# A second early block of weights for the second lap, and 8 MB transfers in two more laps of a streamed mixture of experts

## The chip, the core and the metric

The kernel runs on one core of one Trainium2 chip. The metric is the time of one execution on the device, in microseconds (us); lower is better. TensorE does the matmuls, VectorE, ScalarE and GpSimd the work around them, and SyncE (SP) issues nearly all transfers from the chip's memory into SBUF.

## What is computed

Two layers work on 256 tokens of width 1024 in float32. The first has stick-breaking attention, the second sliding-window attention with sinks; each is followed by a hierarchical mixture of 32 experts (4 groups of 8), of which each token uses two. Cut to the part that matters here:

```python
def hierarchical_moe(x, w_group, b_group, w_router, b_router, w_gate, w_up, w_down):
    ...   # combine: each token's weights for the two chosen experts of its best group, else 0
    for g in range(N_GROUPS):
        h = jax.nn.silu(jnp.einsum('td,edf->tef', xt, w_gate[g])) * jnp.einsum('td,edf->tef', xt, w_up[g])
        y = y + jnp.einsum('tef,efd->td', h * combine[:, g, :, None], w_down[g])
    return y.reshape(B, S, D)
```

An expert has three matrices of 1024 by 512, 6 MB together, so a layer's 32 experts are 192 MB and the program has to read some 430 MB.

## The kernel before

The weights stream through `ring`, a buffer of 12 slots of 2 MB (128 partitions by 4096 floats). An expert takes three places: two for gate and up (first and second half of the 1024 inputs) and one for down. A **lap** is four experts, 12 places, once round the ring; a layer has eight laps, numbered 0 to 7 (`NQ` is 8). `MOE_AT[layer]` names the slot of each place. Places 0, 1 and 2 belong to the lap's first expert, 3, 4 and 5 to the second, 6, 7 and 8 to the third, 9, 10 and 11 to the fourth.

**TensorE** goes through a lap in this order (`quad`): it gathers the tokens (L1515), and for each expert computes gate and up (L1532; a half of an expert is 32 records, the whole 64), adds the expert before into the sums (`combine`, L1502), and computes down (L1596, 32 records). `combine` of expert e-1 stands behind the second gate-and-up half of expert e. Before the second and fourth expert it transposes shares (L1562), and around the fourth expert it runs matmuls whose result nobody uses (L1311). Nothing in this order depends on how the transfers are cut.

**SP** issues the transfers, in an order written out by hand. Before a transfer it waits until the places that it overwrites have been read in the lap before. GpSimd tells it that through one counter, `freed`, which GpSimd raises place after place as TensorE passes (`free_quad`, L725). How a lap is cut differs:

- Lap 0 and lap 7 by `load_quad` and `LOADS`: places 0 and 1 alone, (2, 3), (4, 5), (6, 7) as pairs of 4 MB, then 8, 9, 10 and 11 alone, the last one in three pieces.
- Lap 1 by `load_second`: place 0 in three pieces, place 1 in two, 2 and 3 alone, then as `LOADS`. The first piece of place 0 (512 KB, L623) goes into `ahead`, half of the tile `xT`, while its slot is still being read, and VectorE copies it over later (L1157).
- Laps 2 to 6 by `load_few` and `LOADS_FEW`: three transfers of 8 MB, places 0 to 3, 4 to 7, 8 to 11. Their landing raises `many_landed`; SP waits for that (`tell`, L579) and raises the `landed` counters on which TensorE waits. So SP issues places 0 to 3, is told of the lap before's 8 to 11, issues 4 to 7, is told of 0 to 3, issues 8 to 11, is told of 4 to 7.

All transfers from SP share one queue, and are served in the order of issue. `oT` holds the attention's output until its projection has been read (`wo_psum`), and then, in its upper half, the scratch of the routing (`tiny`).

Of the kernel before, what the change touches and what calls it, by code (L numbers as in the profile page):

```python
# [28 lines left out]
P = 128  # L29
SEQ, D = 256, 1024  # L30
# [65 lines left out]
LOADS_FEW = [(0, 4), (4, 4), (8, 4)]  # L96


LOADS_SECOND = [(0, 1), (1, 1), (2, 1), (3, 1)] + LOADS[3:]


def loads_of(lap):
    return LOADS_FEW if lap in LAPS_FEW else LOADS_SECOND if lap == 1 else LOADS


def score_half(m, a):
# [129 lines left out]
def build(nc, x, first_in_, small_in, w_a, w_moe0, w_b, w_moe1, final_norm, out):  # L236
    w_moe = (w_moe0, w_moe1)
    ctx = ExitStack()
    with ctx:
# [3 lines left out]
        def sem(name):  # L243
            return ctx.enter_context(nc.semaphore(name))
# [97 lines left out]
        oh = tiny(2 * T * EXP).rearrange("p (r t n) -> p r t n", r=2, t=T)  # L342
        among = tiny(T * EXP).rearrange("p (t n) -> p t n", t=T)
        e2 = tiny(T)
        w12 = tiny(2 * T).rearrange("p (r t) -> p r t", r=2)
        thr = tiny(8)
# [27 lines left out]
        gu_third = sem("gu_third")  # L374
        second_in = [sem(f"second_in{l}") for l in range(2)]
        ahead_in = [sem(f"ahead_in{l}") for l in range(2)]
        ahead_copied = [sem(f"ahead_copied{l}") for l in range(2)]
        freed = sem("freed")
        x_in = [sem(f"x_in{t}") for t in range(T)]
# [90 lines left out]
        def slot(b):  # L470
            return ring[:, b, :]
# [61 lines left out]
        def _(sp_):  # L533
# [26 lines left out]
            def load_layer(layer, before):  # L560
# [22 lines left out]
                        sp_.sem_inc(half_landed, 16)  # L583
                        sp_.sem_inc(most_landed, 16)

                def load_few(g, its, count, last_told):

                    issue_many(g, its, 0, 4)
                    if last_told is not None:
                        tell(8, last_told)  # L590
# [3 lines left out]
                    tell(4, count)  # L594

                def laps(r):
# [5 lines left out]
                    seen = sp_.snap(r * (16 * len(LAPS_FEW)))  # L602
                    load_quad(0, at(0), False)
                    load_second(1, at(1), sp_.snap(r * 80 + 80), sp_.snap(r + 1))
                    first = LAPS_FEW[0]
                    load_few(first, at(first), seen + 16, None)
                    with nc.Fori(0, len(LAPS_FEW) - 1, engines=[sp_.engine]) as i:
                        g, count = sp_.snap(i + (first + 1)), sp_.snap(seen + i * 16)
                        load_few(g, at(g), count + 32, count + 16)
                    after = LAPS_FEW[-1] + 1  # L610
                    load_quad(after, at(after), True, sp_.snap(seen + 16 * len(LAPS_FEW)))
                    for g in range(after + 1, NQ):
                        load_quad(g, at(g), True)

                def load_second(g, its, second, copied):

                    half = SLOT // 2
                    place = [slot(MOE_AT[layer][s]) for s in range(4)]
                    src = [source(g, s, 1) for s in range(4)]
                    taken = its * SLOTS_QUAD + layer * RING  # L620
                    block = SLOT // 4
                    sp_.wait_ge(half_psum, T * (layer + 1))
# [3 lines left out]
                    sp_.wait_ge(freed, taken + 1)  # L626
# [3 lines left out]
                    sp_.wait_ge(freed, taken + 2)  # L630
                    sp_.dma_start(place[1][:, half:], src[1][:, half:]).then_inc(second_in[layer], 16)
                    for s in (2, 3):
                        sp_.wait_ge(freed, taken + (s + 1))
                        sp_.dma_start(place[s], src[s]).then_inc(second_in[layer], 16)
                    for s, n in LOADS_SECOND[4:]:
                        b = MOE_AT[layer][s]
                        sp_.wait_ge(freed, taken + (s + n))
                        if s == SLOTS_QUAD - 1:
                            last = source(g, s, n)
                            m, r = slice(half, 3 * SLOT // 4), slice(3 * SLOT // 4, SLOT)  # L640
                            sp_.dma_start(slot(b)[:, 0:half], last[:, 0:half]).then_inc(half_landed, 16)
                            sp_.dma_start(slot(b)[:, m], last[:, m]).then_inc(most_landed, 16)
                            sp_.dma_start(slot(b)[:, r], last[:, r]).then_inc(landed[b], 16)
                        else:
                            sp_.dma_start(ring[:, b:b + n, :].rearrange("p b n -> p (b n)"), source(g, s, n)
                                          ).then_inc(landed[b], 16)
                        if s == 4:

                            sp_.wait_ge(second_in[layer], second)
                            for told in (1, 2):  # L650
                                sp_.sem_inc(landed[MOE_AT[layer][told]], 16)
# [3 lines left out]
                def load_quad(g, its, early, last_told=None):  # L655
                    for s, n in LOADS:
                        src = source(g, s, n)
                        b, r = MOE_AT[layer][s], slice(0, SLOT)
                        if s == 2 and last_told is not None:
                            tell(8, last_told)  # L660
                        if s == 0:

                            r = slice(SLOT // 2, SLOT)
                            if early:
                                sp_.wait_ge(gu_first, its)
                            else:
                                sp_.wait_ge(freed, its * SLOTS_QUAD + (layer * RING + 1))
                            sp_.dma_start(slot(b)[:, 0:SLOT // 2], src[:, 0:SLOT // 2]).then_inc(first_landed, 16)
                        sp_.wait_ge(freed, its * SLOTS_QUAD + (layer * RING + s + n))
                        if n == 2:  # L670
                            sp_.dma_start(ring[:, b:b + n, :].rearrange("p b n -> p (b n)"), src
                                          ).then_inc(landed[b], 16)
                            continue
                        if s == SLOTS_QUAD - 1:

                            m, r = slice(SLOT // 2, 3 * SLOT // 4), slice(3 * SLOT // 4, SLOT)
                            sp_.dma_start(slot(b)[:, 0:SLOT // 2], src[:, 0:SLOT // 2]).then_inc(half_landed, 16)
                            sp_.dma_start(slot(b)[:, m], src[:, m]).then_inc(most_landed, 16)
                        sp_.dma_start(slot(b)[:, r], src[:, r]).then_inc(landed[b], 16)

                return passes(sp_, layer, before, load_quad, None, laps)

# [19 lines left out]
        def _(pool):  # L702
# [24 lines left out]
            def free_experts(layer, before):  # L727
                pool.wait_ge(counted, layer + 1)
                nc.gpsimd.tensor_copy(npass[:, layer:layer + 1], cnt[:, 1:2]).then_inc(routed, 1)

                def free_quad(g, it, lit):
                    for e in range(QUAD):
                        for done in (gu_half, gu_psum, y_psum):
                            free(done, it * QUAD + (e + 1))

                return passes(pool, layer, before, free_quad)

            norm(0)
            free(v_psum, 4)
# [1025 lines left out]
```

## Time and profile before

| | us |
|---|---|
| median of 3 runs (lowest, highest) | 1083.83 (1083.39, 1084.42) |
| the profiled execution's own time | 1084.96 |
| its span, from first to last instruction | 1082.1 |
| TensorE busy in the span | 855.5 (79%) |
| moved | 433.85 MB, mean 401 GB/s |

The profile is of one execution. The page has, among other parts, the span in 40 slices of 27.05 us with the busy share of each engine in tenths, and the chain of work that ended last, followed back from the last instruction. In the rows PE is TensorE, SPq is SP's instruction sequencer, DVE is VectorE and POOL is GpSimd. PEclk is the clock granted to TensorE as a share of the full 2.4 GHz, so that 0.5 is its other level, 1.2 GHz. DMA is the share of the core's 16 DMA engines that were busy.

### The profile page before, as it was taken

The page shows a single profiled execution, that of the slowest core. Times are in us where ns is not written, and L with a number is a line of the kernel's source. Part 1 is how long each engine was busy: PE and PEld are TensorE (multiplying, and loading weights), DVE is VectorE, ACT ScalarE, POOL GpSimd, SP SyncE. Part 2 cuts the span into 40 slices and gives each one's busy share as a digit, 9 for nine tenths or more (in the row PEclk, how much of TensorE's full clock was granted, in tenths as well). Part 3 has the DMA queues.
Part 4 walks back from the last instruction along what each step waited for, and adds up shares of the span by engine and source line. Part 5 has one row for each costly group of instructions (what it writes and reads, how often), then busy time and mean ns, then how long its engine had stood idle before and what let it go on. Part 6 is the DMA issues. An engine that isn't in the chain of part 4 may idle for free.

```text
span 1082.1 us, 23111 instructions
## 1 busy us (share of the span) xinstructions
PE 855.5 (79%) x10032; PEld 518.9 (48%) x10032; DVE 162.9 (15%) x510; ACT 212.4 (20%) x489; POOL 16.3 (2%) x39
## 2 busy tenths in 40 slices
PE   9999999965867766666879999996584857766686
PEld 4787465633534443434545546653252534433343
DVE  1334230100000000000113613110010000100001
ACT  1122131220211112020212513212020201111021
POOL 0000000000000000000001000000000000000000
PEclk9999999988888888887999999998797988888898
DMA  9981679999999999999999967999999999999997
GB/s 382 427 385 65 253 293 433 441 438 429 431 429 434 446 429 431 431 434 420 432 423 428 430 245 298 427 437 443 434 431 426 436 441 434 431 429 436 420 427 296
DMA packets 19465, 433.85 MB, mean 401 GB/s; under 512 B 2160, under 2 KB 2416, under 8 KB 6000
## 3 DMA queue, kind: packets, MB, share of 16 engines
q1 hardware_dynamic: 19440, 433.51, 94.1%
q8 instruction: 17, 0.28, 0.1%
q14 instruction: 8, 0.07, 0.0%
HBM read 432.45 MB, written 1.05 MB: 401 GB/s over the span
## 4 chain that ended last, share of the span: by engine, by line
DMA 63%; PE 33%; DVE 2%; issue 1%; ACT 0%; SPq 0%; DVEq 0%; ACTq 0%; POOLq 0%
DMA ring<-in_w_moe 63%; PE ps L1386 5%; PE ps L1370 5%; PE ps L1532 5%; PE ps L1596 3%; PE ps L1338 3%; PE ps L1620 3%; PE ps L1515 2%; PE ps L1502 1%; PE ps L1311 1%; PE ps L1562 1%; PE ps L1692 1%; PE ps L1435 1%; PE ps L1423 1%; PE ps L1318 1%
## 5 line engine op out<-in xcount | busy, mean ns | idle before, releaser
L1532 PE MATMUL ps<-ring,xT 128*32 128x256 f32 x4096 | 268.6, 407 | 99.5 <-SPq L579 61.6
L1532 PEld LDWEIGHTS ps<-ring,xT 128*32 128x32 f32 x4096 | 128.8, 116 | 207.1 <-SPq L579 66.4
L1596 PE MATMUL ps<-ring,hT 128*32 128x256 f32 x2048 | 141.2, 421 | 103.9 <-SPq L579 85.7
L1596 PEld LDWEIGHTS ps<-ring,hT 128*32 128x32 f32 x2048 | 66.6, 119 | 170.4 <-issue 114.4
L1173 DVE TENSOR_TENSOR sil<-sil,ps 128x128 f32<-128x128 f32 x64 | 18.4, 288 | 570.2 <-ACT sil L875 570.2
L1515 PE MATMUL ps<-oT,h 128*128 128x128 f32 x512 | 79.5, 294 | 1.1 <-DVE oT L1144 0.7
L1502 PE MATMUL ps<-oT 32*128 32x256 f32 x1024 | 73.3, 400 | 8.1 <-ACT oT L878 8.1
L878 ACT ACTIVATE oT<-ps 128x256 f32<-128x256 f32 x64 | 24.5, 383 | 278.5 <-PE ps L1596 278.5
L1515 PEld LDWEIGHTS ps<-oT,h 128*128 128x128 f32 x512 | 64.1, 193 | 27.0 <-issue 19.4
L875 ACT ACTIVATE sil<-ps 128x128 f32<-128x128 f32 x64 | 17.7, 277 | 287.4 <-PE ps L1532 287.4
L866 ACT ACTIVATE xT<-ps,par 128x128 f32<-128x128 f32 x128 | 47.0, 367 | 102.4 <-PE ps L1515 98.6
L1502 PEld LDWEIGHTS ps<-oT 32*128 32x128 f32 x1024 | 46.3, 184 | 37.8 <-issue 20.7
L1370 PE MATMUL ps<-ring,oT 128*128 128x512 f32 x128 | 56.9, 597 | 0.4 <-DVE oT L1247 0.4
L1386 PE MATMUL ps<-xT,ring 128*128 128x256 f32 x256 | 56.9, 381 | 0.0
L1386 PEld LDWEIGHTS ps<-xT,ring 128*128 128x128 f32 x256 | 48.2, 190 | 7.7 <-issue 1.5
L1311 PE MATMUL ps<-par 128*128 128x256 f32 x192 | 50.0, 397 | 0.0
L1135 DVE TENSOR_TENSOR oT<-par,rank 128x128 f32<-128x128 f32 x68 | 16.1, 277 | 177.1 <-PE ps L1515 177.1
L1311 PEld LDWEIGHTS ps<-par 128*128 128x128 f32 x192 | 33.9, 189 | 13.0 <-issue 9.8
L1370 PEld LDWEIGHTS ps<-ring,oT 128*128 128x128 f32 x128 | 23.7, 190 | 28.5 <-issue 28.5
L1562 PEld LDWEIGHTS ps<-par,oT 128*32 128x32 f32 x1024 | 33.1, 120 | 7.7 <-issue 4.0
L1562 PE MATMUL ps<-par,oT 128*32 128x128 f32 x1024 | 36.7, 286 | 0.0
L1338 PE MATMUL ps<-ring,oT 128*128 128x512 f32 x64 | 29.0, 612 | 0.2 <-DVE oT L983 0.2
(142 smaller groups left out, 460.2 us busy)
## 6 DMA issues: line engine op xcount, KB each, us to landing
ring<-in_w_moe SPq DMA_DIRECT2D x16, 4096.0 KB, 19.1
ring<-in_w_moe SPq DMA_DIRECT2D x26, 2048.0 KB, 24.8
ring<-in_w_moe SPq DMA_DIRECT2D x20, 1024.0 KB, 18.7
ring<-in_w_a SPq DMA_DIRECT2D x7, 2048.0 KB, 20.2
ring<-in_w_b SPq DMA_DIRECT2D x4, 2048.0 KB, 35.2
ring<-in_w_moe SPq DMA_DIRECT2D x14, 512.0 KB, 28.3
ring<-in_first SPq DMA_DIRECT2D x1, 1536.0 KB, 9.1
h<-in_x SPq DMA_DIRECT2D x2, 512.0 KB, 14.6
```

Of the source, the lines that this page charges most:

```text
L866: nc.scalar.activation(xg[:, k, :], ps[:, B_XG[k % 2], 0:QUAD * CAP], ACT.Copy, scale=gain[:, gi, k:k + 1]).then_inc(xg_done, 1)
L878: nc.scalar.activation(yq, ps[:, B_Y, 0:D // 4], ACT.Copy).then_inc(y_act, 1)
L1311: MM(ps[:, bank, 2 * P:4 * P], ident, par[:, 0:2 * P], start=True, stop=True)
L1338: return MM(ps[:, 4 + 2 * half + t, :], xTa[:, k, P * t:P * (t + 1)], wv, start=k == 0, stop=k == KD - 1)
L1370: last = MM(ps[:, WO_BANKS[layer][i], :], oT[:, m, P * t:P * (t + 1)], w[:, m, :], start=m == 0, stop=m == KD - 1)
L1386: last = MM(ps[:, j, 0:SEQ], w[:, k, c0:c0 + P], xT[:, k, :], start=k == 0, stop=k == KD - 1)
L1502: last = MM(acc[:, t, c, :], selT[r, e % 2, t, :], yq[r, :], start=False, stop=False, skip_group_check=True)
L1515: last = MM(ps[:, B_XG[k % 2], 0:QUAD * CAP], h[:, t, P * k:P * (k + 1)], selg[:, t, :], start=t == 0, stop=t == T - 1)
L1532: last = MM(ps[CAP * j:CAP * (j + 1), B_GU, 0:2 * P].rearrange("p (u f) -> p u f", u=2), xg[:, kk, CAP * e:CAP * (e + 1)], w[:, k, :, P * ...
L1562: last = MM(ps[CAP * c:CAP * (c + 1), B_SEL, at:at + P], selg[:, t, CAP * (e0 + x):CAP * (e0 + x + 1)], ident, start=True, stop=True, skip ...
L1596: last = MM(ps[CAP * c:CAP * (c + 1), B_Y, 0:256], hT[:, b, CAP * j:CAP * (j + 1)], w[:, j, 256 * c:256 * (c + 1)], start=j == 0, stop=j = ...
L1620: last = MM(ps[:, 6 + i % 2, :], xT[:, k, P * t:P * (t + 1)], w[:, k, :], start=k == 0, stop=k == KD - 1)
```

## The change

Four things are changed.

1. `further`, a second early block: the first quarter (512 KB) of lap 1's place 3 is loaded into the upper half of `oT` as soon as `wo_psum` says that the output projection is done. GpSimd copies it into its slot, once the second expert's first half of lap 0 has been read, ahead of its loop of `freed`. The routing's scratch moves to the lower half of `xT`, and a few of its tiles beside the tables in `oT`.
2. In `load_second` SP waits for TensorE's own counters (`gu_half`, `gu_psum`, `y_psum`) in place of GpSimd's `freed`, for the places up to 3.
3. Lap 1's places 8 to 11 become one transfer of 8 MB.
4. Lap 7's places 0 to 3 and 4 to 7 become 8 MB transfers as in laps 2 to 6 (`load_last`); places 8 to 11 stay single, with place 11 in three pieces.

```diff
-LOADS_SECOND = [(0, 1), (1, 1), (2, 1), (3, 1)] + LOADS[3:]
+LOADS_SECOND = [(0, 1), (1, 1), (2, 1), (3, 1), (4, 2), (6, 2), (8, 4)]
+LOADS_LAST = LOADS_FEW[:2] + LOADS[5:]
...
-        tiny = cutter(flat_o[:, D:2 * D], D)
+        tiny = cutter(xT[:, 0:KD // 2, :].rearrange("p k n -> p (k n)"), D)
...
+        further = flat_o[:, D:2 * D]
...
+                def load_last(g, its, count):
+
+                    issue_many(g, its, 0, 4)
+                    tell(8, count)
+                    issue_many(g, its, 4, 4)
+                    tell(0, count)
+                    for s, n in LOADS_LAST[2:]:
+                        sp_.wait_ge(freed, its * SLOTS_QUAD + (layer * RING + s + 1))
+                        load_place(g, s)
+                    tell(4, count)
...
+                    sp_.wait_ge(wo_psum, 4 * (layer + 1))
+                    sp_.dma_start(further, src[3][:, 0:block]).then_inc(further_in[layer], 16)
                     sp_.wait_ge(half_psum, T * (layer + 1))
                     sp_.dma_start(ahead, src[0][:, 0:block]).then_inc(ahead_in[layer], 16)
...
-                    for s in (2, 3):
-                        sp_.wait_ge(freed, taken + (s + 1))
-                        sp_.dma_start(place[s], src[s]).then_inc(second_in[layer], 16)
+                    sp_.wait_ge(y_psum, read)
+                    sp_.dma_start(place[2], src[2]).then_inc(second_in[layer], 16)
+                    sp_.wait_ge(gu_half, read_next)
+                    sp_.dma_start(place[3][:, block:], src[3][:, block:]).then_inc(second_in[layer], 16)
                     for s, n in LOADS_SECOND[4:]:
+                        if n == 4:
+                            issue_many(g, its, s, n)
+                            continue
...
+                def begin(r):
+
+                    landed_now, read_now = pool.snap(r * 16 + 16), pool.snap((r * NQ + before) * QUAD + 2)
+                    pool.wait_ge(further_in[layer], landed_now)
+                    pool.wait_ge(gu_half, read_now)
+                    pool.sem_inc(fourth_read, 1)
+                    nc.gpsimd.tensor_copy(slot(MOE_AT[layer][3])[:, 0:SLOT // 4], further
+                                          ).then_inc(further_copied[layer], 1)
```

**SP, lap 1 of the first layer.** These rows are SP's instructions from the early block to place 3; a DMA row gives partitions by floats, and in brackets the counters waited for. Before:

```order
L623 DMA xT<-in_w_moe 128x1024 [waits half_psum]
L624 REGISTER_ALU
L625 DMA ring<-in_w_moe 128x1024 [waits gu_first]
L626 ISA
L627 DMA ring<-in_w_moe 128x2048 [waits freed]
L629 DMA ring<-in_w_moe 128x2048 [waits gu_third]
L630 REGISTER_ALU
L631 DMA ring<-in_w_moe 128x2048 [waits freed]
L633 REGISTER_ALU
L634 DMA ring<-in_w_moe 128x4096 [waits freed]
L633 REGISTER_ALU
L634 DMA ring<-in_w_moe 128x4096 [waits freed]
```

In the changed kernel the same stretch of SP reads:

```order
L648 DMA oT<-in_w_moe 128x1024 [waits wo_psum]
L650 DMA xT<-in_w_moe 128x1024 [waits half_psum]
L651 REGISTER_ALU
L652 DMA ring<-in_w_moe 128x1024 [waits gu_first]
L653 ISA
L654 DMA ring<-in_w_moe 128x2048 [waits gu_half]
L656 DMA ring<-in_w_moe 128x2048 [waits gu_third]
L658 DMA ring<-in_w_moe 128x2048 [waits gu_psum]
L660 DMA ring<-in_w_moe 128x4096 [waits y_psum]
L661 REGISTER_ALU
L662 DMA ring<-in_w_moe 128x3072 [waits gu_half]
```

A transfer of 1024 floats stands first, and the last one has 3072 in place of 4096.

**SP, lap 7 of the first layer.** Here the rows run from the lap's first transfer to the last pair and the first single place. Before:

```order
L668 DMA ring<-in_w_moe 128x2048 [waits gu_first]
L669 ISA
L679 DMA ring<-in_w_moe 128x2048 [waits freed]
L669 REGISTER_ALU
L679 DMA ring<-in_w_moe 128x4096 [waits freed]
L669 REGISTER_ALU [waits many_landed02]
L671 DMA ring<-in_w_moe 128x8192 [waits freed]
L669 REGISTER_ALU
L671 DMA ring<-in_w_moe 128x8192 [waits freed]
L669 REGISTER_ALU
L671 DMA ring<-in_w_moe 128x8192 [waits freed]
```

The changed kernel has, up to the first single place:

```order
L579 DMA ring<-in_w_moe 128x16384 [waits freed]
L584 ISA
L577 REGISTER_ALU [waits many_landed02]
L579 DMA ring<-in_w_moe 128x16384 [waits freed]
L609 REGISTER_ALU [waits many_landed00]
L622 DMA ring<-in_w_moe 128x4096 [waits freed]
```

Six transfers have become two, and TensorE learns of places 4 to 7 by one landing, after which SP raises the counters.

**GpSimd, start of the first layer's experts.** The rows run from the number of passes to the loop that raises `freed`. Before:

```order
L729 CAST npass<-cnt 128x1 [waits counted]
L522 UNCONDITIONAL_BRANCH
L516 UNCONDITIONAL_BRANCH
L516 BRANCH_PREFETCH_HINT
L516 ISA
L724 REGISTER_ALU [waits gu_half,gu_psum,y_psum] x3
```

In the changed kernel:

```order
L743 CAST npass<-cnt 128x1 [waits counted]
L529 UNCONDITIONAL_BRANCH
L529 ISA
L754 ISA [waits further_in0]
L756 COPY ring<-oT 128x1024 [waits gu_half]
L523 UNCONDITIONAL_BRANCH
L523 BRANCH_PREFETCH_HINT
L523 ISA
L738 REGISTER_ALU [waits gu_half,gu_psum,y_psum] x3
```

The copy and its two waits stand ahead of the whole loop.

## Rows read from the trace of the kernel before

**Rows 1.** The page: GB/s in 40 slices, and the chain by engine.

```profile
GB/s 382 427 385 65 253 293 433 441 438 429 431 429 434 446 429 431 431 434 420 432 423 428 430 245 298 427 437 443 434 431 426 436 441 434 431 429 436 420 427 296
...
DMA 63%; PE 33%; DVE 2%; issue 1%; ACT 0%; SPq 0%; DVEq 0%; ACTq 0%; POOLq 0%
```

**Rows 2.** The chain in order of time: start, length from issue to landing, what.

```profile
200.09 33.57 DMA ring<-in_w_moe
...
466.36 38.24 DMA ring<-in_w_moe
...
520.19 43.16 DMA ring<-in_w_moe
...
1014.77 37.63 DMA ring<-in_w_moe
```

**Rows 3.** SP in order of time, first layer's lap 1: start, length, line, what.

```profile
141.98 0.33 SPq L623 DMA_DIRECT2D xT<-in_w_moe  x1
150.90 0.33 SPq L625 DMA_DIRECT2D ring<-in_w_moe  x1
...
159.80 2.93 SPq L634 DMA_DIRECT2D ring<-in_w_moe  x2
167.13 14.37 SPq L645 DMA_DIRECT2D ring<-in_w_moe  x5
184.16 0.33 SPq L641 DMA_DIRECT2D ring<-in_w_moe  x1
```

**Rows 4.** Busy time by stretch: length, each engine, granted clock, DMA share, GB/s.

```profile
148.00:153.00 5.00, 4.99 (x52) 3.19 (x53) 1.70 (x9) 1.47 (x4) 0.18 (x1) 1.00 0.24 71
...
1052.40:1058.90 6.50, 6.46 (x64) 2.83 (x65) 0.00 (x0) 0.00 (x0) 0.00 (x0) 0.55 1.03 439
...
253.00:504.60 251.60, 170.30 (x2384) 100.44 (x2384) 18.49 (x72) 38.30 (x83) 0.00 (x0) 0.85 1.00 431
```

**Rows 5.** Issue to landing: place 3, pair (6, 7) with place 8, last of 11.

```profile
DMA to landing us min/median/max: 12.7/12.7/12.7
...
L645 SPq DMA_DIRECT2D ring<-in_w_moe x2: 327/343/359, 175.5 to 175.9; - x2
...
DMA to landing us min/median/max: 19.1/21.3/23.5
...
L643 SPq DMA_DIRECT2D ring<-in_w_moe x1: 424/424/424, 185.0 to 185.0; - x1
...
DMA to landing us min/median/max: 29.4/29.4/29.4
```

**Rows 6.** TensorE in order of time after places 4 to 7 land, laps 2 and 6.

```profile
253.09 3.43 PE L1532 MATMUL ps<-ring,xT 128*32 128x256 f32 x32 [4.34 <-SPq L579]
...
485.32 3.37 PE L1532 MATMUL ps<-ring,xT 128*32 128x256 f32 x32 [6.65 <-SPq L579]
...
495.08 1.15 PE L1502 MATMUL ps<-oT 32*128 32x256 f32 x16
```

**Rows 7.** TensorE in order of time, end of lap 7, first layer, then second.

```profile
543.67 4.94 PE L1532 MATMUL ps<-ring,xT 128*32 128x256 f32 x64 [3.79 <-DMA ring<-in_w_moe]
...
558.36 1.93 PE L1532 MATMUL ps<-ring,xT 128*32 128x256 f32 x32 [1.02 <-DMA ring<-in_w_moe]
...
563.40 0.64 PE L1596 MATMUL ps<-ring,hT 128*32 128x256 f32 x8 [0.54 <-DMA ring<-in_w_moe]
...
1052.44 6.53 PE L1532 MATMUL ps<-ring,xT 128*32 128x256 f32 x64 [3.80 <-DMA ring<-in_w_moe]
...
1060.04 1.93 PE L1596 MATMUL ps<-ring,hT 128*32 128x256 f32 x32
...
1070.63 2.18 PE L1596 MATMUL ps<-ring,hT 128*32 128x256 f32 x32
```

**Rows 8.** GpSimd's groups of instructions: shapes, count, busy us, mean ns, idle before.

```profile
L768 POOL TENSOR_TENSOR ring<-ring,oT 128x512 f32<-128x512 f32 x4 | 5.1, 1266 | 29.0 <-DVE oT L1198 29.0
...
L748 POOL CAST counting<-ring 128x128 bf16<-128x128 f32 x1 | 0.3, 293 | 0.0
```

More of the change, by code:

```diff
@@ L594, in load_few, with load_place @@
                     tell(4, count)
+                def load_last(g, its, count):
+                    issue_many(g, its, 0, 4)
+                    tell(8, count)
+                    issue_many(g, its, 4, 4)
[4 more added lines that the diff above has]
+                    tell(4, count)
+                def load_place(g, s):
+                    b, src, half = MOE_AT[layer][s], source(g, s, 1), SLOT // 2
+                    if s == SLOTS_QUAD - 1:
+                        m, r = slice(half, 3 * SLOT // 4), slice(3 * SLOT // 4, SLOT)
+                        sp_.dma_start(slot(b)[:, 0:half], src[:, 0:half]).then_inc(half_landed, 16)
+                        sp_.dma_start(slot(b)[:, m], src[:, m]).then_inc(most_landed, 16)
+                        sp_.dma_start(slot(b)[:, r], src[:, r]).then_inc(landed[b], 16)
+                    else:
+                        sp_.dma_start(slot(b), src).then_inc(landed[b], 16)
                 def laps(r):
@@ L600, in at @@
                         return sp_.snap(lit + before)
-                    seen = sp_.snap(r * (16 * len(LAPS_FEW)))
-                    load_quad(0, at(0), False)
+                    seen = sp_.snap(r * (16 * (len(LAPS_FEW) + 1)))
+                    load_quad(0, at(0))
                     load_second(1, at(1), sp_.snap(r * 80 + 80), sp_.snap(r + 1))
                     first = LAPS_FEW[0]
[L606 to L613, printed above, removed]
+                    with nc.Fori(0, len(LAPS_FEW), engines=[sp_.engine]) as i:
+                        g, count = sp_.snap(i + first), sp_.snap(seen + i * 16)
+                        load_few(g, at(g), count + 16)
+                    load_last(NQ - 1, at(NQ - 1), sp_.snap(seen + 16 * (len(LAPS_FEW) + 1)))
                 def load_second(g, its, second, copied):
@@ L647, in load_second @@
+                        sp_.dma_start(ring[:, b:b + n, :].rearrange("p b n -> p (b n)"), source(g, s, n)
+                                      ).then_inc(landed[b], 16)
                         if s == 4:
                             sp_.wait_ge(second_in[layer], second)
-                            for told in (1, 2):
-                                sp_.sem_inc(landed[MOE_AT[layer][told]], 16)
+                            sp_.sem_inc(landed[MOE_AT[layer][1]], 16)
+                            sp_.wait_ge(further_copied[layer], copied)
+                            sp_.sem_inc(landed[MOE_AT[layer][2]], 16)
@@ L652, in load_second, with load_quad @@
                             sp_.wait_ge(ahead_copied[layer], copied)
                             sp_.sem_inc(first_landed, 16)
-                def load_quad(g, its, early, last_told=None):
+                def load_quad(g, its):
                     for s, n in LOADS:
[L657 to L660, printed above, removed]
+                        b, src = MOE_AT[layer][s], source(g, s, n)
@@ L661, in load_quad @@
                         if s == 0:
[L663 to L667, printed above, removed]
+                            sp_.wait_ge(freed, its * SLOTS_QUAD + (layer * RING + 1))
                             sp_.dma_start(slot(b)[:, 0:SLOT // 2], src[:, 0:SLOT // 2]).then_inc(first_landed, 16)
+                            sp_.dma_start(slot(b)[:, SLOT // 2:], src[:, SLOT // 2:]).then_inc(landed[b], 16)
@@ L669, in load_quad @@
+                            continue
                         sp_.wait_ge(freed, its * SLOTS_QUAD + (layer * RING + s + n))
@@ L672, in load_quad @@
                                           ).then_inc(landed[b], 16)
[L673 to L679, printed above, removed]
+                        else:
+                            load_place(g, s)
                 return passes(sp_, layer, before, load_quad, None, laps)
@@ L734, in free_quad @@
                             free(done, it * QUAD + (e + 1))
-                return passes(pool, layer, before, free_quad)
+                def begin(r):
[5 more added lines that the diff above has]
+                                          ).then_inc(further_copied[layer], 1)
+                return passes(pool, layer, before, free_quad, begin)
             norm(0)
```

32 lines of the change are left out of this document (13 added, 19 removed).

## Prediction

> **What bounds the kernel now.** I read the page first. The bytes moved per slice stand near 430 GB/s except in two places, slices 4 to 6 and slices 24 and 25, and at the end [rows 1]. Those two dips are the attention parts, where the ring is full and TensorE has to pass before anything can be issued. The chain says the same: 63% of it are transfers, 33% TensorE [rows 1]. So each layer has two regimes. From its lap 1 on the transfer queue is the bound; from the end of lap 7 through the next attention TensorE is. Then I read the chain in order of time. Its long pieces are the weight transfers: one lands at 200.09 + 33.57 = 233.66, and one at 466.36 + 38.24 = 504.60 [rows 2]. Between these lie 14 transfers of 8 MB, so one takes 19.35 us, two take 38.7, and the stretch runs at 431 GB/s with DMA share 1.00 [rows 4]. TensorE is busy for only 170 of its 252 us [rows 4]. The third look is at the hand-over: what TensorE still has to do when the last weights land. The last piece of lap 7 lands at 520.19 + 43.16 = 563.35 in the first layer [rows 2], and TensorE takes it at 563.40, after 0.54 us of waiting [rows 7]. In the second layer it arrives there without a wait worth the name: places 6 and 7 land at 1014.77 + 37.63 = 1052.40 [rows 2], and from 1052.44 to 1070.63 + 2.18 = 1072.81 it works through [rows 7]. The two bounds are tied at the end of a layer. That is the fact on which this prediction rests.
>
> **The early block.** Taken out of lap 1's place 3 are 512 KB, at 431 GB/s [rows 4] 1.2 us of queue. They move to the gap between the end of the projection and the first release by TensorE: from 148 to 153 the DMA share is 0.24 of 5 us, so 3.8 us are idle [rows 4], enough for 1.2. The other early block, issued at 141.98, now lands 1.2 us later, still ahead of the issue at 150.90 that waits for TensorE [rows 3]. Behind the shortened place 3 the queue must not run dry. Place 3 is issued at 159.80 + 2.93 - 0.33 = 162.4 and lands 12.7 us later, at 175.1; the pair (4, 5) is issued at 167.13 [rows 3, 5], 8 us ahead, so a landing at 173.9 leaves the cover whole. Gain: 1.2 us per layer.
>
> **GpSimd's copy and SP's waits.** The copy is 128 by 1024. The trace has none like it. Below it stands a copy of 128 by 128 at 0.29 us, and above it two operands of 128 by 512 at 1.27, which doubled gives 2.5 [rows 8]. I take 1.5, between them, since it has one operand. It starts with the release at 162.4, and all of `freed` is queued behind it. The first that SP then needs is that of place 5, for the issue at 167.13 [rows 3]; even 2.5 us end at 164.9. SP asks for the copy's end only with place 3 landed. For places 0 to 3 SP no longer asks GpSimd, which removes a hop of some 0.1 us from issues that have cover. Cost and gain: nothing. If the cover were gone each us of the copy would be one of queue.
>
> **Places 8 to 11 of lap 1 in one transfer.** Before, the pair (6, 7) lands at 175.5 + 19.1 = 194.6 and the last piece of 11 at 185.02 + 29.4 = 214.4 [rows 5]: 19.8 us where a transfer of 8 MB takes 19.35. Gain 0.45. It is issued when place 11 has been read, at 184.16 [rows 3], 9 us before the queue gets to it. Place 8 comes later to TensorE, some 3 us of wait in a lap that has to wait for lap 2's landing at 233.66 anyway, since TensorE is ahead of the queue there.
>
> **Lap 7's first eight places.** Before, they take from 504.60 to 543.6, or 39.0 us, against 38.7 for two of 8 MB: gain 0.3 [rows 2, 7]. SP now passes the news on. In lap 6 the same landing falls at about 504.60 - 19.35 = 485.25 and TensorE starts at 485.32 [rows 2, 6]; cost 0.1. So the landing of places 6 and 7 moves 1.2 + 0.45 + 0.3 - 0.1 = 1.85 us ahead, and that of the last piece as much.
>
> **What this costs.** Places 4 and 5 used to land 10 us ahead of 6 and 7, and TensorE was through with them; it waits 3.8 us for place 6 [rows 7]. Now all four come at once, and behind the landing stand also the second expert's second half, `combine` of the first, and the second expert's down. Laps 2 to 6 show this stretch as it will be. From the landing, 485.32, to the end of the `combine` ahead of the third expert's down, 495.08 + 1.15, are 10.9 us [rows 6]. From the third expert's down to the end of the fourth's are 1060.04 to 1072.81, 12.8 us, less 0.25 for its stretched last record (2.18 against 1.93), 12.5 [rows 7]. Together 23.4 us. Before it was 543.67 to 564.04 and 1052.44 to 1072.81, 20.4 us in both layers [rows 7]; the first of these includes 1.02 and 0.54 us of waits [rows 7] that now vanish. The end moves by 23.4 - 20.4 - 1.85 = +1.15 us, and the last weights, landing at landing + 19.8, are no longer waited for.
>
> **The clock.** TensorE comes out of a wait at the low level: 0.55 of 2.4 GHz is granted in the 6.5 us after 1052.40 [rows 4]. In lap 6 half an expert takes 3.37 us there, in lap 2 3.43, against 1.93 at the high one [rows 6, 7]; that is in the 10.9. But the two whole experts at the place in question took 4.94 and 6.53 [rows 7]: after nearly the same wait the low clock lasted longer in the second, by 1.6 us of work. Before, that was hidden behind the transfers; now it isn't. The bounds are 0 and 1.6 per layer. I take 0.8, as nothing in the rows says which of the two comes.
>
> The Trainium skill (TensorE: Matmul & The Clock Gate, "What's actually happening") says that the gate's activity window is free-running and its effect varies from run to run. The two rows agree in kind; by it the middle is right and single runs would spread by the 1.6 us.
>
> **Sum.** Per layer 1.15 + 0.8 = 1.95 us slower. The first layer's share is passed on whole, as TensorE sets the pace until the second layer's lap 1 [rows 1]. I take the second layer as equal, so +3.9. The profiled execution took 1084.96 us (span 1082.1, 2.9 outside), so it would take 1088.9. It lies 1.1 above the median of 1083.83, which gives **1087.7**. With the clock's bounds: +2.3 to +5.5, or 1086.1 to 1089.3. A measurement of this kernel can tell 0.2%, 2.2 us.
>
> **Rivals.** *The queue gains more and the lag doesn't reach the end (faster).* Per layer the change saves four transfers in lap 7 and five in lap 1, and adds one. If each held the queue for the length of its issue, 0.33 to 0.43 us, take 0.38 [rows 3, 5], eight were 3.0 us. With the early block's 1.2, less 0.1, the landing would move by 4.1 and the end by 3.0 - 4.1 = -1.1 per layer: 1081.6. It decides from a landing 3.0 us earlier. Against it: 39.0 and 38.7 differ by 0.3 for four transfers. Chance 0.12.
> The Trainium skill (DMA: Bandwidth & Descriptors, "Anatomy of one DMA") puts a fixed cost of about 2 us on a transfer; eight would be 16 us per layer, and the time some 1054. The rows have 0.75 for them, since the next transfer is always queued.
>
> *The low end (no change that can be told).* The clock comes back early in both layers and the queue saves 0.2 more per layer: +1.9, 1085.7. For it: lap 2 and lap 6 show the early return, 230 us apart. Chance 0.22.
>
> *The change doesn't reach its aim.* The block's gap is used up, or GpSimd's copy holds `freed` back and the queue runs dry at (4, 5). The 1.2 is lost and a gap added, twice: 1087.7 + 2.4 = 1090.1 or more. It needs a copy over 8 us, against 2.5 at most [rows 8]. Chance 0.08.
>
> **Chances.** Forecast, 1086.1 to 1089.3: 0.58, and the three above. The range leaves out the faster case and most of the worst: 1084.4 to 1089.6. Faster by over 0.2%: 0.12. Within: 0.22. Slower: 0.66.
>
> **What would show it.** The second layer's places 4 to 7 should be followed by 23 to 25 us of TensorE without a wait, and no wait for a transfer should stand in the fourth expert of lap 7; a wait there refutes the lag. The queue from lap 1's place 1 to the landing of lap 7's place 7 should be 1.9 us shorter; transfers of 19.35 us in laps 1 and 7 show the 0.75. The half expert after the landing should take 3.3 to 3.5 us, or be followed by slow records if the clock stays low. A gap in the queue near 171, or near 194, would show that the issues came late. I am wrong if the end is still set by a landing, or if the transfers save much more than their bytes.

## The result, and the profile after

The changed kernel takes 1087.42 us (median of 7 runs, 1086.37 to 1089.33), the kernel before 1084.42 in the same comparison (1083.39 to 1085.84). The ratio is 1.0029, with a 95% interval from 1.0020 to 1.0039: slower by 3.1 us or 0.3%. Forecast were 1087.7 us, and slower.

The profiled execution of the changed kernel has a span of 1085.6 us, against 1082.1. Its page first: the moved bytes in 40 slices of 27.1 us, then the chain by engine.

```profile
GB/s 383 427 381 77 250 319 435 441 439 430 425 435 442 435 427 435 430 442 432 415 425 430 370 245 323 440 447 427 430 435 435 437 427 432 432 444 430 430 418 229
...
DMA 63%; PE 33%; DVE 2%; issue 1%; SPq 0%; ACT 0%; DVEq 0%; ACTq 0%; POOLq 0%
```

Nothing stands out there against [rows 1]: the slices of a layer's middle are as full, and the last one is emptier, 229 GB/s against 296, as TensorE works on for longer after the last weights. The chain in order of time answers [rows 2] (start, length from issue to landing, what):

```profile
200.10 31.29 DMA ring<-in_w_moe
...
464.07 38.22 DMA ring<-in_w_moe
502.75 38.25 DMA ring<-in_w_moe
...
1013.46 38.23 DMA ring<-in_w_moe
```

Lap 2's first transfer lands at 231.39 where it landed at 233.66, so 2.3 us are gained by then. Lap 6's last lands at 502.29 against 504.60, the same 2.3, for transfers of 19.35 us as before. The third row is the transfer of places 4 to 7 of lap 7, which lands at 541.00 where 6 and 7 used to at 543.6. The queue has done what it was asked to. SP's rows in the first layer's lap 1 show how (start, length, line; answering [rows 3]):

```profile
139.41 0.43 SPq L648 DMA_DIRECT2D oT<-in_w_moe  x1
141.87 0.33 SPq L650 DMA_DIRECT2D xT<-in_w_moe  x1
150.76 0.33 SPq L652 DMA_DIRECT2D ring<-in_w_moe  x1
```

The new early block goes out at 139.41, behind the last piece of lap 0, and every issue that waits for TensorE stands where it stood to within 0.2 us. GpSimd's copy has this row (line, kind, count, duration ns min, median and max, first and last start):

```profile
L756 POOL COPY ring<-oT x2: 1037/1040/1042, 162.4 to 672.8; 128x1024 f32<-128x1024 f32 x2
```

Now the end of lap 7, which answers [rows 7]. These are TensorE's rows in order of time, first layer, then second, with the idle time ahead and what ended it in brackets:

```profile
532.52 1.91 PE L1555 MATMUL ps<-ring,xT 128*32 128x256 f32 x32
541.08 3.64 PE L1555 MATMUL ps<-ring,xT 128*32 128x256 f32 x32 [6.65 <-SPq L586]
544.64 1.54 PE L1525 MATMUL ps<-oT 32*128 32x256 f32 x16
...
551.43 1.15 PE L1525 MATMUL ps<-oT 32*128 32x256 f32 x16
...
563.15 1.93 PE L1619 MATMUL ps<-ring,hT 128*32 128x256 f32 x32
...
1051.77 3.64 PE L1555 MATMUL ps<-ring,xT 128*32 128x256 f32 x32 [6.57 <-SPq L586]
1055.34 2.09 PE L1525 MATMUL ps<-oT 32*128 32x256 f32 x16
...
1074.44 1.93 PE L1619 MATMUL ps<-ring,hT 128*32 128x256 f32 x32
```

Before, the last down was cut in two by a wait for the last piece of the weights, and the fourth expert had another one [rows 7]. Both waits are gone: from 541.08 to 565.08 TensorE runs 24.0 us through, and from 1051.77 to 1076.37 it runs 24.6, where both were 20.4. The second half of the second expert's gate and up stands behind the landing now, with what follows it. The clock is seen in the busy times of four short stretches (PEclk is the number behind POOL's):

```profile
541.00:544.70 3.70, 3.62 (x36) 1.41 (x36) 0.00 (x0) 0.00 (x0) 0.00 (x0) 0.50 1.00 425
544.70:548.00 3.30, 3.30 (x55) 2.18 (x56) 0.60 (x2) 0.28 (x1) 0.00 (x0) 0.88 1.05 447
1051.70:1055.30 3.60, 3.54 (x32) 1.38 (x32) 0.00 (x0) 0.00 (x0) 0.00 (x0) 0.50 0.98 419
1055.30:1059.10 3.80, 3.80 (x52) 2.26 (x52) 0.60 (x2) 0.28 (x1) 0.00 (x0) 0.71 1.02 435
```

In both layers the half expert runs wholly at 1.2 GHz after 6.6 us of waiting; in the second layer most of the next 2 us does too.

The account of the span: the `combine` behind the last down begins at 565.59 in the first layer, against 564.54 (its start in the trace of before), +1.05. In the second layer it begins at 1076.88 against 1073.32, +3.56, so the second layer adds 2.5. What follows is unchanged, and the span is 3.5 longer.

### The profile page after: what moved, and what is told of

The parts are those of the page before. It is cut to its first block, busy times and chain, and to the rows that moved or that the text cites. A ratio compares the mean times of both kernels' runs of the same rounds, so it can differ in the third digit from the quotient of the medians.

```text
span 1085.6 us, 23117 instructions
## 1 busy us (share of the span) xinstructions
PE 867.6 (80%) x10032; PEld 524.3 (48%) x10032; DVE 162.9 (15%) x510; ACT 212.6 (20%) x489; POOL 18.4 (2%) x41
## 3 DMA queue, kind: packets, MB, share of 16 engines
HBM read 432.45 MB, written 1.05 MB: 399 GB/s over the span
## 4 chain that ended last, share of the span: by engine, by line
DMA 63%; PE 33%; DVE 2%; issue 1%; SPq 0%; ACT 0%; DVEq 0%; ACTq 0%; POOLq 0%
DMA ring<-in_w_moe 62%; PE ps L1555 6%; PE ps L1409 5%; PE ps L1393 5%; PE ps L1619 3%; PE ps L1643 3%; PE ps L1361 2%; PE ps L1525 2%; PE ps L1538 2%; PE ps L1334 1%; DMA ring<-in_first 1%; PE ps L1715 1%; PE ps L1585 1%; PE ps L1458 1%; PE ps L1446 1%
## 5 line engine op out<-in xcount | busy, mean ns | idle before, releaser
L1619 PE MATMUL ps<-ring,hT 128*32 128x256 f32 x2048 | 144.4, 429 | 100.2 <-SPq L586 82.5
L1555 PEld LDWEIGHTS ps<-ring,xT 128*32 128x32 f32 x4096 | 126.3, 115 | 201.5 <-SPq L586 85.0
L1525 PE MATMUL ps<-oT 32*128 32x256 f32 x1024 | 81.5, 436 | 8.1 <-ACT oT L901 8.1
L901 ACT ACTIVATE oT<-ps 128x256 f32<-128x256 f32 x64 | 24.6, 384 | 285.4 <-PE ps L1619 285.4
L1538 PE MATMUL ps<-oT,h 128*128 128x128 f32 x512 | 78.4, 291 | 1.1 <-DVE oT L1167 0.7
L1525 PEld LDWEIGHTS ps<-oT 32*128 32x128 f32 x1024 | 51.2, 206 | 43.0 <-issue 24.5
L1585 PE MATMUL ps<-par,oT 128*32 128x128 f32 x1024 | 39.5, 301 | 0.0
L1393 PEld LDWEIGHTS ps<-ring,oT 128*128 128x128 f32 x128 | 23.7, 190 | 28.5 <-issue 28.5
## 6 DMA issues: line engine op xcount, KB each, us to landing
ring<-in_w_a SPq DMA_DIRECT2D x7, 2048.0 KB, 20.4
```

The costliest lines, as they stand in the source:

```text
L901: nc.scalar.activation(yq, ps[:, B_Y, 0:D // 4], ACT.Copy).then_inc(y_act, 1)
L1393: last = MM(ps[:, WO_BANKS[layer][i], :], oT[:, m, P * t:P * (t + 1)], w[:, m, :], start=m == 0, stop=m == KD - 1)
L1525: last = MM(acc[:, t, c, :], selT[r, e % 2, t, :], yq[r, :], start=False, stop=False, skip_group_check=True)
L1538: last = MM(ps[:, B_XG[k % 2], 0:QUAD * CAP], h[:, t, P * k:P * (k + 1)], selg[:, t, :], start=t == 0, stop=t == T - 1)
L1555: last = MM(ps[CAP * j:CAP * (j + 1), B_GU, 0:2 * P].rearrange("p (u f) -> p u f", u=2), xg[:, kk, CAP * e:CAP * (e + 1)], w[:, k, :, P * ...
L1585: last = MM(ps[CAP * c:CAP * (c + 1), B_SEL, at:at + P], selg[:, t, CAP * (e0 + x):CAP * (e0 + x + 1)], ident, start=True, stop=True, skip ...
```

## The experiments

Each kernel was compared with the kernel before on one chip, with interleaved runs. The theory is called **lag**: TensorE has more to do behind the landing of places 4 to 7 than it had behind that of 6 and 7. What a run was expected to show by another cause is called the rival. The diffs are against the changed kernel unless the text says otherwise; where one ends in `...`, the rest of its edit only fits SP's routines for the laps, and their counters, to this cut. The first four kernels take the change apart.

**Only the early block.** Laps 1 and 7 are cut as before; the early block and SP's waits on TensorE's counters stay.

```diff
-LOADS_SECOND = [(0, 1), (1, 1), (2, 1), (3, 1), (4, 2), (6, 2), (8, 4)]
-LOADS_LAST = LOADS_FEW[:2] + LOADS[5:]
+LOADS_SECOND = [(0, 1), (1, 1), (2, 1), (3, 1), (4, 2), (6, 2)] + LOADS[5:]
+LOADS_LAST = LOADS
...
```

> Only the early block (with SP's waits on TensorE's own counters) is left of the change; laps 1 and 7 are cut as before. Theory (lag): the slowdown comes from places 4 to 7 of lap 7 landing at once, and the early block by itself is a gain: 512 KB less in the queue, 1.2 us per layer, so about 2.4 us faster than before (ratio 0.998). The queue's landing of places 6 and 7 in lap 7 moves ahead by 1.2 us in each layer, counted from the attention's end. Rival (block): the early block, GpSimd's copy or the moved waits cost the time; then this kernel is 1 to 3 us slower than before.

Measured: 1081.2 us (8 runs), ratio 0.9971, interval 0.9961 to 0.9982. It is faster by 3.1 us, so the early block, with SP's moved waits, isn't the cause of the loss. The 2.4 that its bytes are worth lie within the interval (2.0 to 4.2 us).

**Early block and lap 1, lap 7 as before.**

```diff
-LOADS_LAST = LOADS_FEW[:2] + LOADS[5:]
+LOADS_LAST = LOADS
...
```

> The changed kernel with lap 7 cut as before; early block and the 8 MB transfer of lap 1 stay. Theory (lag): 1.2 + 0.45 us per layer are saved and nothing is paid at the end, so about 3.3 us faster than before (ratio 0.997) and 6 us faster than the changed kernel; TensorE needs 20.4 us from the landing of places 6 and 7 to the end of the last down. Rival (lap 1): the 8 MB transfer of lap 1 makes TensorE late for the rest of the layer; then no gain, or +1 us.

Measured: 1080.65 us (6 runs), ratio 0.9965, interval 0.9953 to 0.9977. That is 3.8 us faster than before, and by the ratios 6.9 faster than the changed kernel. So all of the loss, and more, sits in lap 7. What the 8 MB transfer of lap 1 adds to the early block alone, 0.6 us for both layers, is within the intervals and can't be told from these times.

**Pairs for places 4 to 7 only.** In lap 7, places 0 to 3 are one transfer of 8 MB as in the changed kernel; (4, 5) and (6, 7) are pairs.

```diff
-LOADS_LAST = LOADS_FEW[:2] + LOADS[5:]
+LOADS_LAST = LOADS_FEW[:1] + LOADS[3:]
...
```

> The changed kernel, but in lap 7 places 4 to 7 are two pairs again; places 0 to 3 stay one transfer. Theory (lag): it is the landing of 4 and 5 together with 6 and 7 that costs, so this is as fast as the kernel with the old lap 7: 3.3 to 3.7 us faster than before. Rival (any 8 MB transfer in lap 7 costs, by SP passing the news on or by places 0 to 3 coming late): 0 to 2 us slower than before.

Measured: 1080.33 us (5 runs), ratio 0.9963, interval 0.9949 to 0.9977. One cut, between places 5 and 6, is worth 7 us. TensorE's rows at the end of its lap 7, in both layers:

```profile
541.01 5.35 PE L1561 MATMUL ps<-ring,xT 128*32 128x256 f32 x64 [1.95 <-DMA ring<-in_w_moe]
...
555.70 1.93 PE L1561 MATMUL ps<-ring,xT 128*32 128x256 f32 x32 [0.62 <-DMA ring<-in_w_moe]
...
560.74 0.64 PE L1625 MATMUL ps<-ring,hT 128*32 128x256 f32 x8 [0.54 <-DMA ring<-in_w_moe]
...
1048.54 3.66 PE L1561 MATMUL ps<-ring,xT 128*32 128x256 f32 x64 [1.89 <-DMA ring<-in_w_moe]
...
1068.23 0.64 PE L1625 MATMUL ps<-ring,hT 128*32 128x256 f32 x8 [0.51 <-DMA ring<-in_w_moe]
```

The third expert starts at 541.01, within 0.1 us of where the changed kernel gets its landing, and both waits for single places are back: the end is set by the last weights again, 20.4 us after, at 561.38, and they come 2.7 us sooner than before. The expert takes 5.35 us in the first layer and 3.66 in the second (3.64 at full clock), so the clock was low for part of the first; that cost nothing, since the wait for the last piece is there in both. This version beats both kernels.

**Only lap 7.** Lap 7 as in the changed kernel, no early block, lap 1 cut as before.

```diff
-LOADS_SECOND = [(0, 1), (1, 1), (2, 1), (3, 1), (4, 2), (6, 2), (8, 4)]
+LOADS_SECOND = [(0, 1), (1, 1), (2, 1), (3, 1), (4, 2), (6, 2)] + LOADS[5:]
...
-                    sp_.wait_ge(wo_psum, 4 * (layer + 1))
-                    sp_.dma_start(further, src[3][:, 0:block]).then_inc(further_in[layer], 16)
...
-                    sp_.dma_start(place[3][:, block:], src[3][:, block:]).then_inc(second_in[layer], 16)
+                    sp_.dma_start(place[3], src[3]).then_inc(second_in[layer], 16)
...
-                return passes(pool, layer, before, free_quad, begin)
+                return passes(pool, layer, before, free_quad)
...
```

> Only lap 7 is changed: 8 MB transfers for places 0 to 3 and 4 to 7, no early block, lap 1 cut as before. Theory (lag): the end of each layer comes 23.4 to 24.6 us after the landing in place of 20.4, the landing 0.2 earlier: 2.8 to 4.0 us per layer, 5.6 to 8 us slower than before (ratio 1.005 to 1.007). Rival (the end is still set by the last weights): 0 to 1 us slower.

Measured: 1090.56 us (5 runs), ratio 1.0058, interval 1.0044 to 1.0072: 6.3 us slower. TensorE's rows, the half expert behind the landing and the last down, in both layers:

```profile
543.59 3.64 PE L1559 MATMUL ps<-ring,xT 128*32 128x256 f32 x32 [5.21 <-SPq L586]
...
566.22 1.93 PE L1623 MATMUL ps<-ring,hT 128*32 128x256 f32 x32
...
1057.33 3.64 PE L1559 MATMUL ps<-ring,xT 128*32 128x256 f32 x32 [6.58 <-SPq L586]
...
1079.09 1.93 PE L1623 MATMUL ps<-ring,hT 128*32 128x256 f32 x32
```

543.59 to 568.15 are 24.6 us, and 1057.33 to 1081.02 are 23.7. The landing comes at 543.6, as before. The parts add up: -3.8 from the rest of the change (early block and lap 1) and +6.3 from lap 7 give +2.5, where +3.1 was measured; the difference of 0.6 is within the intervals.

**The cause doubled.** In lap 7 of the changed kernel places 8 to 11 are one transfer too, so that the third expert's down and the whole fourth expert stand behind the last landing.

```diff
-LOADS_LAST = LOADS_FEW[:2] + LOADS[5:]
+LOADS_LAST = LOADS_FEW
...
```

> The cause doubled: in lap 7 of the changed kernel places 8 to 11 are one 8 MB transfer too. Theory (lag): TensorE has the third expert's down and the whole fourth expert behind the last landing, 14.5 us as in lap 6 (504.77 to 519.22 in the trace of before), where before 0.7 us stood behind it; with the landing 2.4 us ahead of before that is 11.5 us per layer, 23 us slower than before (ratio 1.021). Rival (what counts is the number of transfers): at most as slow as the changed kernel, 3 us.

Measured: 1108.62 us (4 runs), ratio 1.0228, interval 1.0212 to 1.0243, or 24.7 us slower, where the theory had 23. With fewer and larger transfers the loss is eight times that of the change. The rows of the third expert's down and of the last down:

```profile
560.69 3.64 PE L1618 MATMUL ps<-ring,hT 128*32 128x256 f32 x32 [7.69 <-SPq L586]
...
574.13 1.93 PE L1618 MATMUL ps<-ring,hT 128*32 128x256 f32 x32
```

From 560.69 to 576.06 are 15.4 us (13.9 in the second layer, where the clock returns sooner), as 14.5 was expected.

**Less work behind the landing, first try.** The unused matmuls around the fourth expert (two groups of three, 1.49 us each) are left out of every lap, in the changed kernel and in the kernel before.

```diff
-WARM_LAST = (3, 3, 0)
+WARM_LAST = (0, 0, 0)
```

> The changed kernel without the two groups of matmuls around the fourth expert whose result nobody uses (three each, 1.49 us a group). Theory (lag): in lap 7 of the changed kernel TensorE works from the landing of places 4 to 7 to the end without a wait, so 3.0 us less work per lap end the layer 3.0 us sooner, up to what the last weights allow (they land 19.8 us after that landing, TensorE ends at 24.0 to 24.6, so up to 3.7 us can be had): 6 us faster than the changed kernel, about 2.5 to 3 us faster than before. Rival (the end is set by the last weights): less than 1 us faster than the changed kernel, or slower if the clock falls without these matmuls.

Measured: 1088.08 us (6 runs), ratio to before 1.0038, interval 1.0025 to 1.0050. It isn't faster than the changed kernel, where the theory had 6 us; by the time alone the rival (the end is set by the last weights) would be right. The trace says otherwise. TensorE's rows from the first layer's landing on:

```profile
541.06 3.55 PE L1555 MATMUL ps<-ring,xT 128*32 128x256 f32 x32 [4.25 <-SPq L586]
...
559.47 1.94 PE L1619 MATMUL ps<-ring,hT 128*32 128x256 f32 x32
...
569.77 2.18 PE L1341 MATMUL ps<-par,h 128*128 128x128 f32 x9 [4.91 <-issue]
```

541.06 to 561.41 are 20.35 us, 3.6 less than 24.0, and the second layer's stretch is 20.3, 4.3 less. That is somewhat more than the 3.0 us of work left out, and down to what the last weights allow. The lag behaved as expected. What took it back stands in the third row: in the middle of the 16 transposes that open the second attention TensorE idles for 4.91 us, and "issue" as the releaser means that it waited for nothing the profile shows. After it the granted clock is 0.50 from 570 to 574 and 0.86 from 574 to 578, where the changed kernel has 1.00 from 569 to 590. SP's issue of the second piece of place 11 of the next layer's lap 0 tells the sum: 652.63 here against 648.80, 3.8 us later, though lap 7 ended 3.7 sooner, so 7.5 us are lost in between. The kernel before without these matmuls has the same stall.

> The kernel before without the same two groups. Theory (lag): before, the end of lap 7 waits for the last weights, so taking work away there gains nothing: 0 to 1 us faster than before, or up to 1 us slower where the clock falls. Rival (TensorE sets the end in the kernel before too): 3 us per layer, 6 us faster.

Measured: 1092.66 us (5 runs), ratio 1.0078, interval 1.0064 to 1.0092: 8.8 us slower by the medians (8.5 by the ratio), which neither the theory nor the rival expected. Its rows:

```profile
558.57 3.35 PE L1532 MATMUL ps<-ring,xT 128*32 128x256 f32 x32 [2.96 <-DMA ring<-in_w_moe]
...
573.04 2.18 PE L1318 MATMUL ps<-par,h 128*128 128x128 f32 x9 [4.66 <-issue]
...
1075.31 1.93 PE L1532 MATMUL ps<-ring,xT 128*32 128x256 f32 x32 [2.96 <-DMA ring<-in_w_moe]
```

Here the matmuls' absence only lengthened a wait for weights (2.96 for 1.02 of [rows 7]) and let the clock fall ahead of the second half of the fourth expert, which made the first layer's end 0.9 us later; in the second layer the half behind the same wait ran at full clock (third row). The stall came on top, after the same seven transposes.

**Less work, the instructions kept.** To tell the stall from the lag, the same matmuls are made 16 columns wide, so that nothing moves in the list of instructions.

```diff
-                    MM(ps[:, bank, 2 * P:4 * P], ident, par[:, 0:2 * P], start=True, stop=True)
+                    MM(ps[:, bank, 2 * P:2 * P + 16], ident, par[:, 0:16], start=True, stop=True)
```

> The changed kernel with the unused matmuls around the fourth expert narrowed from 256 to 16 columns: the same number of instructions at the same places, but some 0.6 us in place of 3.0. In the run that left them out the end of lap 7 came sooner by 3.6 and 4.3 us, and a stall of 4.9 us with no releaser, followed by low clock, appeared in the attention behind the first layer and took it back. Theory (the stall hangs on where the instructions lie): with the count of instructions kept it is gone, lap 7 ends 3 us sooner per layer, and the kernel is 5 to 7 us faster than the changed one, 2 to 4 faster than before (ratio 0.996 to 0.998). Rival (the stall comes from TensorE's lower activity): it is there again, and the time equals the changed kernel's.

Measured: 1084.69 us (11 runs), ratio to before 1.0005, interval 0.9996 to 1.0014. The stall is gone, and by the ratios the kernel is 2.6 us faster than the changed one. The direction is the theory's, the size half of the 5 to 7 us that it had. The row of a group shows why (first layer), and the one behind it the last down:

```profile
555.93 0.84 PE L1334 MATMUL ps<-par 128*128 128x16 f32 x6
...
562.34 1.93 PE L1619 MATMUL ps<-ring,hT 128*32 128x256 f32 x32
```

A group still takes 0.84 us where it took 1.56, so 1.4 us are taken from a layer's end and not 2.4; the stretch is 541.69 to 564.27, or 22.6 us, in the first layer and 21.9 in the second, where the clock also came back sooner (3.34 us for the half expert, against 3.64).

> The kernel before with the same narrowing. Theory (lag and position): the ends of lap 7 are set by the last weights, so nothing is gained there, and without the stall nothing is lost but what the low clock costs the last half expert (up to 1.5 us per layer): 0 to 2 us slower than before (ratio 1.000 to 1.002), where leaving the matmuls out cost 8.8. Rival (activity): the stall stays, 7 to 9 us slower.

Measured: 1084.74 us (11 runs), ratio 1.0004, interval 0.9994 to 1.0013. The same 1.4 us taken out of each layer's end of the kernel before gain nothing. The two kernels now take the same time. The rows of the first layer, and the last one of the second:

```profile
558.53 3.50 PE L1532 MATMUL ps<-ring,xT 128*32 128x256 f32 x32 [2.11 <-DMA ring<-in_w_moe]
...
565.55 1.15 PE L1502 MATMUL ps<-oT 32*128 32x256 f32 x16 [0.50 <-ACT oT L878]
...
567.51 1.97 PE L1318 MATMUL ps<-par,h 128*128 128x128 f32 x16 [0.81 <-DVE h L1187]
...
1073.27 0.64 PE L1596 MATMUL ps<-ring,hT 128*32 128x256 f32 x8 [0.52 <-DMA ring<-in_w_moe]
```

In the second layer the end is set by the last weights, as before: TensorE waits for the last piece (last row). In the first it isn't: the wait ahead of the last half expert grows to 2.11 us, the half runs at the low clock (3.50 for 1.93), and the `combine` behind the last down begins at 565.55 against 564.54. So less work there even cost 1.0 us.

The 16 transposes run in one piece again, third row. That speaks for a stall bound to the number of instructions ahead of them, or to where they come to lie, and against one bound to TensorE's activity, since both narrowed kernels have less activity and no stall. It isn't proof: a narrowed group is still busy for 0.84 us of 1.56, where the groups that were left out are busy for none. The Trainium skill (Runtime: NRT & Kernel Launch, "Instruction fetch mechanics") says that an engine's instructions are fetched in blocks and that a taken branch to a block not at hand stalls it. These transposes follow the end of the expert loop, but the stall stands seven transposes behind it and not at the branch, and no row here shows a fetch, so the mechanism stays open.

**The clock by itself.** In the changed kernel, 24 unused matmuls stand before the second half of each second expert, to keep TensorE busy while it waits for places 4 to 7.

```diff
+                        if e == 1:
+                            warm(B_HT, 24)
                         if e:
                             gate_up(e, 1)
```

> The changed kernel with 24 more unused matmuls (0.25 us each, 6 us) before the second half of each lap's second expert, so that TensorE is busy while it waits for places 4 to 7. It costs 6 us in laps where nothing is waited for, so the time grows; what is read is the end of lap 7. Theory (clock): the half expert after the landing takes 1.9 us in place of 3.6, and the stretch from the landing to the end of the last down 21.5 to 22 us in place of 24.0 and 24.6. Rival (the stretch is long for another reason): 24 us again.

Measured: 1107.97 us (one run). The rows of both layers:

```profile
542.53 10.63 PE L1334 MATMUL ps<-par 128*128 128x256 f32 x48
553.09 1.93 PE L1555 MATMUL ps<-ring,xT 128*32 128x256 f32 x32
...
573.12 1.93 PE L1621 MATMUL ps<-ring,hT 128*32 128x256 f32 x32
...
1074.93 1.93 PE L1555 MATMUL ps<-ring,xT 128*32 128x256 f32 x32
...
1094.96 1.93 PE L1621 MATMUL ps<-ring,hT 128*32 128x256 f32 x32
```

I had taken 0.25 us for a matmul that takes 0.44, so the group ran past the landing and the total says nothing. The stretch can be read: at full clock the half expert takes 1.93 us, and 553.09 to 575.05 and 1074.93 to 1096.89 are both 21.96. Set against 24.0 and 24.6 the low clock costs 2.0 and 2.6 us of each stretch. That is the larger part of the 3.6 and 4.2 us by which the stretch outgrew the 20.4 of before. The other 1.6 us are work that stays at full clock.

An estimate from these numbers: with a stretch of 21.96 and the landings as they were, 2.6 and 1.7 us sooner, the first layer would end 1.0 us sooner than before and the second 0.1 sooner. So the change would not be slower if TensorE came out of its wait at full clock. No run shows this total.

## Why the prediction was right

**What bounds the kernel.** The tie between TensorE and the queue at the end of a layer held. Taking 1.4 us of TensorE's work out of each layer's end gains nothing before the change and 2.6 us after it.

**The early block.** Forecast 1.2 us per layer. From the issue of place 1's first half to the landing of lap 2's first transfer, four traces tell it: before 77.8 and 77.4 us in the two layers (the first is 200.09 + 33.57 - 155.89), with only lap 7 changed 78.4 and 78.4, with the early block alone 76.0 and 76.7, in the changed kernel 75.6 and 76.0. So the block is worth 1.3 to 2.1 by the means of its two layers, 1.65 between; the forecast was 0.45 low. Two kernels with the same lap 1 differ by 1 us in the same layer, which is twice this step's error.

**The 8 MB transfer of lap 1.** Forecast 0.45 us per layer. The same two stretches are 75.8 and 76.9 in the kernel with the old lap 7, so with the changed kernel's the mean is 76.1 against 76.35 without, 0.3 less; the times give 0.3 per layer too. Neither is clear of that spread. It was not shown to be more than nothing. Its late place 8 makes TensorE wait 3.10 us, and TensorE still waits 0.77 us at the start of lap 2 in the first layer, so it cost nothing, as forecast, but with less than 1 us to spare.

**GpSimd's copy and the waits.** Forecast nothing, with 1.5 us for the copy and 2.5 at most. It took 1.04, on no path.

**Lap 7's first eight places.** Forecast 0.3 sooner, less 0.1. From 502.29 to 541.00 are 38.7 against 39.0, and TensorE starts 0.08 later.

**The landing.** Forecast 1.85 sooner per layer; 2.6 in the first and, with the 1.05 carried over taken off, 1.05 + 1052.44 - 1051.77 = 1.7 in the second.

**The lag.** Forecast 23.4 us at the early return of the clock, up to 25.0, and 24.2 as the value taken, against 20.4. The four stretches that show it are 24.0, 24.6, 24.6 and 23.7, with a mean of 24.2. This step carried the sign, and by the estimate above only together with the low clock in it.

**The clock.** The middle of the bounds, 0.8, was right in the mean. That is luck, as the prediction says itself that no row told which bound comes: 0.3 to 1.2 came on top of the 23.4. The full-clock stretch of 21.96 shows that 1.4 us of low clock were in the 23.4 already. The runs of the changed kernel lie 3.0 us apart at most, those of the kernel before 2.45, so this chance hardly shows in the total.

**The sum.** Each layer was taken as +1.95. They gave +1.05 and +2.5, so the equal halves were wrong; +3.6 in the span and +3.1 in the medians are close to the +3.9.

**The rivals.** The faster case needed 0.38 us for each transfer less; lap 7's four fewer give 0.3 together. The time of some 1054 us, set beside it for 2 us a transfer, doesn't come out of the prediction's own way of adding: 3.0 us of lag against 16 + 1.1 sooner, in two layers, gives some 1056. The kernel with three transfers in lap 7, which has the fewest of all, is the slowest of those that compute the same work. The case of a queue that runs dry didn't occur: from 165 to 176 the DMA share is 1.02. Its condition was misread too: with the copy starting at 162.4 and place 3 landing at 173.9, it takes a copy of over 11 us, not 8. The low end of the sum is excluded by the interval's lower bound of 1.0020 only just.

**What was not seen.** The prediction took places 4 to 7 in one landing as given by the change. It didn't ask whether its gain could be had without it: counted from the issue of place 1's first half, the third expert starts 0.3 and 0.5 us later with the pairs than in the changed kernel, and the lag is won back.

## What to carry over

Where a stream bounds a kernel, large transfers belong in its middle, where the consumer has slack, and smaller ones ahead of its end. What matters there is the work that stands behind the last few landings, and that work has to be summed against the time that the remaining transfers take. Here the larger transfers gained 0.3 us for 16 MB, while four places in one landing put 3.8 us more behind it, and the gain of the rest of the change, 1.9 us per layer, went with it. Where TensorE waits before such a landing, its clock belongs in the sum: after waits of 5.2 to 6.7 us the half expert took 3.3 to 3.6 us in place of 1.93.

## What the hardware showed

Leaving six matmuls out of a loop body made TensorE stall for 4.66 and 4.91 us in straight code behind the loop, with nothing to wait for, in two kernels, and cost 7 to 8 us with the low clock that followed; with the same instructions narrowed to 16 columns no stall came. A change that alters the number of instructions can move such a stall in or out, and its price here is more than twice that of the change under study. A group of unused float32 matmuls of 16 columns still takes 0.84 us for its six records, where one of 256 columns takes 1.56.

The same wait didn't always cost the same clock. After 2.96 us of waiting the last half expert took 3.35 us in one layer and 1.93 in the other, in one execution; after 1.95 and 1.89 us a whole expert took 5.35 and 3.66.
